# A hybrid RWKV / SSD / attention backbone: the 64x64 triangular inverse of the RWKV mixer starts from 16x16 blocks that VectorE inverts

## The chip, the cores and the metric

The kernel runs on one core of a Trainium2 chip. The metric is the device time of one execution in microseconds (us). The engines are PE (matmul; PEld is its weight load), DVE (VectorE), ACT (ScalarE), POOL (GpSimd) and SP, which here only issues DMAs.

## What is computed

Four layers over 256 context and 256 latent tokens of width 1024 (T = 512): RWKV-7, Mamba-2 SSD, windowed attention, RWKV-7, each followed by a convolutional FFN. The change touches only the two RWKV mixers (layers 0 and 3). Their recurrence, in both directions:

```python
def step(s, inp):
    r_t, w_t, k_t, v_t, kk_t, a_t = inp
    s_kk = jnp.einsum('bhvk,bhk->bhv', s, kk_t)
    s = (s * w_t[:, :, None, :] - s_kk[..., None] * (kk_t * a_t)[:, :, None, :]
         + v_t[..., None] * k_t[:, :, None, :])
    return s, jnp.einsum('bhvk,bhk->bhv', s, r_t)
```

The kernel does it by chunks of 64 tokens. Within a chunk the removals (s_kk) depend on each other, which makes a triangular 64x64 system for each head, chunk and direction; the kernel inverts its unit triangular matrix and then carries the state from chunk to chunk.

## The kernel before

The program is written for each engine by hand; every engine runs its list in its own order and waits on semaphores. `lag` lets DVE have one instruction under way while it issues the next; `vec_last` makes it wait until all that were issued have ended.

Two heads lie on the 128 partitions. A feature tile i (of KD = 8) holds two heads, 8 chunks and two directions; q = 2i + d names tile and direction. The work of a tile is done in two slots, h = 2i + s with s = 0 and 1, each for four of the eight chunks in both directions. `slot_steps` (L2346) writes the order of all engines: element k of a list `inv` (the inverse), then element k of `chain`, then the steps of `beside` with that k. The steps:

- Staging of the next tile, beside: kf, TS, L01, L23, TL, KS, KE, sc0, sc1 (two scans), sub0, sub1, sum1, pr0, pn, ax, ar (on POOL), pr1, pr2, rm, ad, sd, bsum, bs, BV, VT. ad0 and ad1 give the scaled removals of both directions, ar0 and ar1 the decayed ones.
- G: the gram matrix of removals, 8 matmuls of 64x64, copied to NS by ACT; DVE copies its entries next to the diagonal into an identity that ACT wrote (step I), and transposes. R and H: the other grams, masked by DVE into G1R and G2, copied by ACT into BK.
- The inverse grows block by block over the five LEVELS 2, 4, 8, 16, 32. A level is Z (8 matmuls for a direction, from the gram and the inverse so far), an ACT copy to ZB, X (8 matmuls), and a DVE copy under a mask of the level into INV (`x_step`, L3030). Up to level 16, DVE then transposes both directions together (L3035), since the next level needs the inverse and its transpose.
- The chain, one slot later, over the chunks c: W (PE), copy (ACT), U (PE, with the inverse), copy (DVE, L3039), S (PE) and state update (DVE, L3050; its scaled addend comes from ACT, L2807). For each c and both directions these are six elements, W W U U S S.
- P1, P2, P2v, P3: what follows for a finished tile. Slot 16 has only the chain, and matmuls of the output (O) between.

Most matmuls of these steps are recorded at one line of a helper, L2453, those of small ACT copies at L2713. In the trace every fp32 matmul is two records. Before the slots, the six projections run with weights through WR; the staging of tile 0 lies beside the last of them (`STAGED`). SP loads the weights, and after the event sd1 of tile 7 the output weights of parts 2 and 3 (OUT_W), then those of the other parts.

Of the kernel before, what the change touches and what calls it, by code (L numbers as in the profile page):

```python
# [14 lines left out]
P = 128  # L15
D = 1024
KD = D // P
# [5 lines left out]
DEPTH = 4  # L23
# [10 lines left out]
Q = 64  # L34
NQ = T // Q
ORDER_Q = [[0, 1, 2, 3, 4, 5, 6, 7], [3, 2, 1, 0, 7, 6, 5, 4]]
LEVELS = (2, 4, 8, 16, 32)
# [15 lines left out]
HALF_CONST = ["id64", "id64", "pair0", "pair1", "lev2_0", "lev2_1", "lev4_0", "lev4_1", "lev8_0", "lev8_1",  # L53
              "lev16_0", "lev16_1", "lev32_0", "lev32_1"]
# [79 lines left out]
def program(nc, a, out, draft, scratch, layers=range(DEPTH), mixers=True, only=range(DEPTH)):  # L134
    C = Counts(draft)
    ctx = ExitStack()
    with ctx:
# [19 lines left out]
        E2 = sb("E2", 3)  # L157
        def los(l):
            return SEG if l == DEPTH - 1 else 0
# [26 lines left out]
        scratch_stored = sem("scratch_stored")  # L186
        loads_started = sem("loads_started")
# [2127 lines left out]
        NS = [[sub() for _ in range(2)] for _ in range(2)]  # L2315
# [10 lines left out]
        HALF = (slice(0, Q), slice(Q, P))  # L2326

# [18 lines left out]
        def slot_steps(h):  # L2346
# [17 lines left out]
            inv = [("G", both[0], s), ("G", both[1], s), ("R", i, s), ("H", both[0], s)]  # L2364
            for m in range(len(LEVELS)):
                inv += [(k, q, s, m) for k in "ZX" for q in both]
                if m == 0:
                    inv.append(("H", both[1], s))

            beside = []  # L2370
            if s == 0:
                if i + 1 < KD:
                    beside += [(k, n, i + 1) for k, n in (
                        (2, "kf"), (5, "TS"), (10, "L01"), (12, "L23"), (13, "sc0"), (14, "TL"), (14, "KS"), (16, "sub0"),
                        (17, "sc1"), (22, "KE"), (24, "sub1"))]
# [7 lines left out]
            beside.append((5, "Rv", i, s))  # L2383
            if h + 1 < SLOTS:
                beside += [(22 + d, "I", 2 * ((h + 1) // 2) + d, (h + 1) % 2) for d in range(2)]
            steps = [("I", d, 0) for d in range(2)] if h == 0 else []
            for k, step in enumerate(inv):
                steps.append(step)
                if k < len(chain):
                    steps.append(chain[k])  # L2390
                steps += [b[1:] for b in beside if b[0] == k]
            if s == 0 and i:
# [6 lines left out]
                  ("BV", "BVv", "rm0", "ad0", "rm1", "ad1"), ("sd0", "sd1"))  # L2399

        def thread_before(q, s):
            return (q, 0) if s else (q - 2, 1)
# [20 lines left out]
        def rwkv_sp(l):  # L2423
# [18 lines left out]
            parts_sp(f"mo{l}", a["rw_wo"][j], [(m, 0) for m in range(2)])  # L2442
            sp.wait_ge(vec_done, C.at(f"{t}.t{KD - 1}.sd1"))
# [5 lines left out]
        def rwkv_pe(l, lo):  # L2449
# [42 lines left out]
            def grams(q, s):  # L2492
                i, d = q // 2, q % 2
                if q >= 2 or s:
                    q0, s0 = thread_before(q, s)
                    pe.wait_ge(vec_done, C.at(f"{t}.{q0}.xt{s0}{len(LEVELS) - 1}"))
# [740 lines left out]
```

## Time and profile before

| | |
|---|---|
| median of 3 runs | 3686.14 us (3684.2 to 3686.76) |
| the profiled execution, span | 3683.4 us, mean granted TensorE clock 0.994 |
| PE busy | 3603.5 us, 98% |
| PE weight load busy | 2679.8 us, 73% |
| DVE busy | 2601.4 us, 71% |
| ACT busy | 1235.5 us, 34% |
| slots of layer 0 | from 264 to 693 us |
| slots of layer 3 | from 3008 to about 3415 us |

The span goes from the first to the last instruction of the profiled execution and lies 2.7 us under the median. Busy time counts what an engine executes, not its waits. PE's records overlap (matmuls are pipelined), so their rate is read from the distance of their starts. A row of windows gives, for a stretch, its length, each engine's busy time with its number of records, the granted clock and the DMA share.

### The profile page before, as it was taken

What the parts mean: (1) busy time and instruction counts of PE and PEld (TensorE: products, weight loads), DVE (VectorE), ACT (ScalarE), POOL (GpSimd) and SP (SyncE); (2) the same over time, 40 slices, a digit from 0 to 9 for tenths busy, and PEclk for the clock granted to TensorE, in tenths of its full rate; (3) what the DMA queues carried; (4) which work ended last, traced back from release to release, by engine and by line L of the source; (5) the groups of instructions that cost most, each with busy time, mean ns of one, the idle gap of its engine ahead of it and who ended that gap; (6) DMA issues with size and microseconds to landing.
All of it is one profiled execution on the core that took longest, in us unless ns stands there. A gap on an engine that the chain in (4) does not pass through costs nothing. (4 is left out here: it accounts for less than half of the span.)

```text
span 3683.4 us, 86595 instructions
## 1 busy us (share of the span) xinstructions
PE 3603.5 (98%) x34789; PEld 2679.8 (73%) x34789; DVE 2601.4 (71%) x4800; ACT 1235.5 (34%) x2734; POOL 316.4 (9%) x273
## 2 busy tenths in 40 slices
PE   6999999999999999999999999999999999999999
PEld 2449889688877454555887866588876558888887
DVE  7987777489998666563898955479986866776431
ACT  3036665233301434430232014323312046665210
POOL 2011101000000323220000000000001000110000
PEclk8999999999999999999999999999999999999999
DMA  6640000144443233223443520144433620000454
GB/s 204 212 130 4 4 4 16 36 135 129 134 149 102 89 100 103 78 81 97 127 131 120 166 74 25 34 126 135 129 116 105 213 71 4 4 4 15 126 152 134
DMA packets 481450, 351.40 MB, mean 95 GB/s; under 512 B 25280, under 2 KB 450568, under 8 KB 478888
## 3 DMA queue, kind: packets, MB, share of 16 engines
q1 hardware_dynamic: 454632, 235.94, 22.1%
q0 software_dynamic: 26432, 110.07, 8.6%
q8 instruction: 272, 4.46, 0.5%
q14 instruction: 114, 0.93, 0.1%
HBM read 344.76 MB, written 1.18 MB: 94 GB/s over the span
## 5 line engine op out<-in xcount | busy, mean ns | idle before, releaser
L2453 PE MATMUL PS<-WORK 64*64 64x64 f32 (+2 forms) x13088 | 558.9, 223 | 3.9 <-DVE WORK L3030 1.8
L2453 PEld LDWEIGHTS PS<-WORK 64*64 64x64 f32 (+1 forms) x13088 | 473.9, 136 | 72.8 <-ACT WORK L2713 23.9
L267 PE MATMUL PS<-H,WR 128*128 128x512 f32 (+1 forms) x1424 | 477.1, 494 | 0.0
L560 DVE SCALAR_TENSOR_TENSOR WORK<-WORK,SC 128x512 f32<-128x512 f32 x616 | 418.5, 748 | 0.7
L267 PEld LDWEIGHTS PS<-H,WR 128*128 128x128 f32 x1424 | 268.0, 190 | 187.3 <-issue 167.2
L1443 PE MATMUL PS<-BIG,WR 128*128 128x512 f32 (+1 forms) x944 | 329.0, 502 | 5.7 <-DMA WR<-in_rw_wo_dram 1.7
L2713 ACT ACTIVATE WORK<-PS 128x256 f32<-128x256 f32 (+3 forms) x720 | 224.2, 336 | 276.5 <-PE PS L2453 244.9
L1443 PEld LDWEIGHTS PS<-BIG,WR 128*128 128x128 f32 x944 | 176.1, 190 | 133.9 <-issue 112.7
L981 ACT ACTIVATE WORK<-PS 128x512 f32<-128x512 f32 x252 | 134.1, 540 | 328.1 <-PE PS L914 280.0
L540 POOL DMA_DIRECT2D WORK<-in_ada_w_dram x88 | 66.2, 752 | 1861.3 <-DVE WORK L560 1050.8
L914 PE MATMUL PS<-BIG 128*128 128x256 f32 x984 | 223.9, 380 | 0.0
L267 PE MATMUL PS<-WORK,WR 128*128 128x512 f32 (+1 forms) x544 | 211.7, 545 | 1.6 <-DMA WR<-in_rw_wr_dram 1.6
L914 PEld LDWEIGHTS PS<-BIG 128*128 128x128 f32 x984 | 186.0, 190 | 25.1
L914 PE MATMUL PS<-H,BIG 128*128 128x256 f32 x768 | 177.6, 380 | 0.8 <-ACT H L697 0.7
L914 PE MATMUL PS<-BIG,WORK 128*128 128x256 f32 x792 | 176.3, 379 | 0.0
L267 PEld LDWEIGHTS PS<-WORK,WR 128*128 128x128 f32 x544 | 102.0, 190 | 101.7 <-issue 88.3
L1062 DVE SCALAR_TENSOR_TENSOR WORK<-WORK,PV 128x510 f32<-128x510 f32 x252 | 171.7, 745 | 2.3 <-ACT WORK L992 2.3
L3030 DVE COPY_PREDICATED WORK<-K,PS 128x128 f32<-128x128 int32 x320 | 100.3, 324 | 94.1 <-PE PS L2453 91.6
L914 PEld LDWEIGHTS PS<-BIG,WORK 128*128 128x128 f32 x792 | 150.5, 190 | 20.5
L914 PEld LDWEIGHTS PS<-H,BIG 128*128 128x128 f32 x768 | 145.2, 190 | 22.5 <-ACT H L697 3.0
L914 PE MATMUL PS<-H,WR 128*128 128x256 f32 x672 | 150.4, 379 | 0.0
L2453 PE MATMUL PS<-BIG,WORK 64*64 64x64 f32 x1920 | 146.4, 228 | 3.8 <-DVE WORK L3039 2.1
(352 smaller groups left out, 6194.6 us busy)
## 6 DMA issues: line engine op xcount, KB each, us to landing
WORK<-in_ada_w_dram POOLq DMA_DIRECT2D x88, 1024.0 KB, 6.1
WR<-in_ffn_w_in_dram SPq DMA_DIRECT2D x220, 256.0 KB, 2.9
BIG<-in_ffn_w_in_dram SPq DMA_DIRECT2D x132, 256.0 KB, 3.4
WR<-in_ffn_w_out_dram SPq DMA_DIRECT2D x106, 256.0 KB, 2.8
WR<-in_ssd_w_in_dram SPq DMA_DIRECT2D x96, 256.0 KB, 2.9
BIG<-scratch_dram POOLq DMA_DIRECT2D x8, 2048.0 KB, 8.0
BIG<-in_ffn_w_out_dram SPq DMA_DIRECT2D x36, 256.0 KB, 3.3
BIG<-in_ada_w_dram SPq DMA_DIRECT2D x4, 2048.0 KB, 18.2
```

The costliest lines, as they stand in the source:

```text
L267: mm = pe.matmul(outs, WR[:, slot, k, 0:m], rhs(k), start=first and k == 0, stop=last and k == nk - 1)
L540: pool.dma_start(AW[:, 2048 * h:2048 * h + 2048].rearrange("p (k c) -> p k c", k=4), rows(a["ada_w"][l])[:, 4 * h:4 * h + 4, n * 512:n * 5 ...
L560: lag(vec.scalar_tensor_tensor(ACC3[:, s_], w, by, ACC3[:, s_], ALU.mult, ALU.add), label)
L914: mm = pe.matmul(out, lhs(k), rhs(k), start=start and k == 0, stop=stop and k == 3)
L981: s(act.activation(EV[f % 2][:, n0:n0 + n, :], ps[:, 0:n, :], ACT.Copy), lab(f, "e" + bank))
L1062: lag(vec.scalar_tensor_tensor(dst, whole[h][:, :, t // 2:SEG - 1 + t // 2], tap(t, h, f), dst, ALU.mult, ALU.add), lab(f, "cv") if (t, h) ...
L1443: mm = pe.matmul(PS[:, bank, lo:T], WR[:, opened[label], k, :], rhs(8 * r + k), start=r == 0 and k == 0, stop=last and k == nk - 1)
L2453: return pe.matmul(o, lhs, rhs, start=start, stop=stop)
L2713: s(act.activation(dst, src, ACT.Copy), f"{t}.{label}")
L3030: lag(vec.copy_predicated(y, level.bitcast(mybir.dt.int32), PS[:, 3 + d, 4 * Q:4 * Q + P].rearrange("p (c k n) -> p c k n", c=4, n=n)), f" ...
```

## The change

The levels 2, 4 and 8 go, with step G's DVE part and the identities. In their place the 16x16 diagonal blocks are inverted directly, one block on each of the 128 partitions:

- The grams of a tile (both slots' chunks, step GT) are made in the slot before, at k = 12 and 14 of slot (i-1,1); for tile 0 at the end of the staging. For direction 1 the operands are swapped, so that both directions have the same triangle.
- SP stores them to DRAM (four DMAs for a tile, rows of 256 bytes) and, when they have landed, loads them as 128 blocks of 16x16 into BTN: runs of 64 bytes.
- DVE inverts each block in place (step IB, j = 1 to 14 at k = 1 to 14 of slot (i,0)): a product into BTP and an add, with `vec_last` before each.
- SP stores BTN (128 KB), waits, and loads it by rows into XB: again runs of 64 bytes.
- DVE expands XB into INV (step E: k = 19 of slot (i,0) for its half, k = 1 of slot (i,1) for the other): two products with the mask tri16, and one transpose.
- The levels 16 and 32 follow as before on PE, at k = 20, 21, 23, 24 of slot (i,0) and 2, 4, 6, 8 of slot (i,1). The staging steps are laid out anew; sum1, pr0 and pn0 move from s = 1 to s = 0.

```diff
-LEVELS = (2, 4, 8, 16, 32)
+LEVELS = (16, 32)
+BLK = 16
+BLOCK_STRIDE = 128 * (Q + 1)
...
+            more = i + 1 < KD
+            levels = [(k, q, s, m) for m in range(len(LEVELS)) for k in "ZX" for q in both]
+            early, late = [], []
+            for k, step in ((2, ("R", i, s)), (3 - 2 * s, ("H", both[0], s)), (6 - 3 * s, ("H", both[1], s))):
+                early.append((k, *step))
+            late.append((5, "Rv", i, s))
+            at = (20, 21, 23, 24) if s == 0 else (2, 4, 6, 8)
+            early.append((at[0] - 1, "E", i, s))
+            early += [(at[n // 2], *step) for n, step in enumerate(levels)]
             if s == 0:
+                late += [(j_, "IB", i, j_) for j_ in range(1, BLK - 1)]
+                if more:
+                    late += [(k, n, i + 1) for k, n in (
+                        (1, "kf"), (3, "TS"), (9, "L01"), (11, "L23"), (12, "sc0"), (13, "TL"), (13, "KS"), (14, "sub0"),
+                        (15, "sc1"), (18, "KE"), (19, "sub1"), (21, "sum1"), (21, "pr0"), (23, "pn0"))]
                 if i >= 2:
+                    late += [(k, n, i - 2) for k, n in ((15, "P1"), (17, "P2"), (20, "P2e"), (21, "P2v"), (23, "P3"))]
+            elif more:
+                early += [(12, "GT", i + 1, 0), (14, "GT", i + 1, 1)]
+                late += [(k, n, i + 1) for k, n in (
+                    (0, "pn1"), (1, "ax0"), (2, "ar0"), (3, "pr1a"), (3, "ax1"), (4, "pr2a"), (4, "ar1"), (5, "rm0"),
+                    (5, "pr1b"), (6, "ad0"), (7, "pr2b"), (9, "rm1"), (10, "ad1"), (14, "pct"), (15, "VT"), (16, "bsum"),
+                    (17, "bs"), (20, "BV"), (24, "BVv"), (24, "sd0"), (24, "sd1"))]
+            steps = []
+            for k in range(25):
+                steps += [e[1:] for e in early if e[0] == k]
                 if k < len(chain):
                     steps.append(chain[k])
+                steps += [b[1:] for b in late if b[0] == k]
...
 # rwkv_sp
+            wide, narrow = blocks_dram
+            for i in range(KD):
+                for s_ in range(2):
+                    for d in range(2):
+                        sp.wait_ge(act_done, C.at(f"{t}.{2 * i + d}.n{s_}"))
...
+                    for h, hs in enumerate(HALF):
+                        dst = bass.AP(wide.tensor, 8 * s_ * BLOCK_STRIDE + h * (Q * Q + Q),
+                                      [[Q, Q], [BLOCK_STRIDE, 8], [1, Q]])
+                        sp.dma_start(dst, NSALL[hs, s_].rearrange("p d c f -> p (d c) f")).then_inc(
...
+                sp.wait_ge(gram_stored, C.at(f"{t}.t{i}.grams"))
...
+                sp.dma_start(BTN[:, :].rearrange("p (i j) -> p i j", j=BLK),
+                             bass.AP(wide.tensor, 0, [[BLK * (Q + 1), P], [Q, BLK], [1, BLK]])).then_inc(
...
+                sp.wait_ge(vec_done, C.at(f"{t}.t{i}.ib"))
+                sp.dma_start(narrow.rearrange("(p c) -> p c", p=P), BTN[:, :]).then_inc(
...
+                sp.wait_ge(inverse_stored, C.at(f"{t}.t{i}.stored"))
...
+                sp.dma_start(XB.rearrange("p (x j) -> p x j", j=BLK),
+                             narrow.rearrange("(x t j) -> t x j", x=16, j=BLK)).then_inc(
...
             sp.wait_ge(vec_done, C.at(f"{t}.t{KD - 1}.sd1"))
...
 # rwkv_vec
+            def block_inverse(i, j_):
+                if j_ == 1:
+                    vec.wait_ge(blocks_loaded, C.at(f"{t}.t{i}.blocks"))
+                    lag(vec.memset(BTN[:, 0:BLK * BLK:BLK + 1], 1.0))
+                shape = [P, BLK - 1 - j_, j_]
+                below, product = BIJ[:, j_ + 1:BLK, 0:j_], BTP[:, 0:shape[1] * j_].rearrange("p (i j) -> p i j", j=j_)
                 vec_last()
+                lag(vec.tensor_tensor(product, BIJ[:, j_ + 1:BLK, j_:j_ + 1].broadcast_to(shape),
+                                      BIJ[:, j_:j_ + 1, 0:j_].broadcast_to(shape), ALU.mult))
+                vec_last()
+                lag(vec.tensor_tensor(below, below, product, ALU.add), f"{t}.t{i}.ib" if j_ == BLK - 2 else None)
+
+            def expand(i, s_):
+                vec.wait_ge(inverse_loaded, C.at(f"{t}.t{i}.inverse"))
...
+                    lag(vec.tensor_tensor(dst, XBS[:, s_, d].unsqueeze(2).broadcast_to([P, 4, 4, BLK]), keep, ALU.mult))
+                vec_last()
...
+                lag(vec.transpose(half(INVX[:, 0:4:3]), half(INVX[:, 1:3])), f"{t}.{i}.xi{s_}")
```

## Rows read from the trace of the kernel before

**Rows 1.** The page: busy time of each engine, and DMA queue q1.

```profile
PE 3603.5 (98%) x34789; PEld 2679.8 (73%) x34789; DVE 2601.4 (71%) x4800; ACT 1235.5 (34%) x2734; POOL 316.4 (9%) x273
...
q1 hardware_dynamic: 454632, 235.94, 22.1%
```

**Rows 2.** Windows, pairs of slots of layer 0: first line names the columns.

```profile
core 0: us, PE busy (x) PEld busy (x) DVE busy (x) ACT busy (x) POOL busy (x), PEclk, DMA share, GB/s
...
311.50:361.70 50.20, 50.09 (x1490) 46.52 (x1487) 36.61 (x91) 31.00 (x82) 5.96 (x4) 1.00 0.02 4
...
572.50:625.40 52.90, 52.62 (x1494) 47.29 (x1492) 38.87 (x94) 32.05 (x82) 5.92 (x4) 1.00 0.02 4
625.40:670.80 45.40, 44.74 (x1376) 42.66 (x1372) 27.00 (x76) 19.04 (x59) 0.00 (x0) 1.00 0.10 27
```

**Rows 3.** Windows, pairs of slots of layer 3: the first and the last middle one.

```profile
3053.80:3102.80 49.00, 47.84 (x1371) 43.39 (x1368) 34.34 (x90) 30.79 (x81) 4.86 (x4) 1.00 0.02 4
...
3302.90:3352.70 49.80, 48.85 (x1374) 43.83 (x1371) 35.81 (x92) 31.85 (x83) 4.87 (x4) 1.00 0.02 4
```

**Rows 4.** Windows, single slots of layer 0.

```profile
264.00:285.00 21.00, 19.40 (x460) 16.33 (x458) 12.93 (x25) 13.30 (x28) 0.00 (x0) 0.95 0.01 3
285.00:311.50 26.50, 26.50 (x818) 25.56 (x816) 21.30 (x50) 15.41 (x45) 5.96 (x4) 0.98 0.02 4
...
414.60:441.50 26.90, 26.59 (x686) 22.19 (x683) 17.60 (x43) 17.00 (x41) 0.00 (x0) 1.00 0.01 3
441.50:467.20 25.70, 25.70 (x808) 24.76 (x806) 21.19 (x52) 15.33 (x43) 5.95 (x4) 1.00 0.02 5
```

**Rows 5.** Timeline of PE: start us, us, what; a packed stretch and what follows.

```profile
420.68 1.13 PE L2453 MATMUL PS<-K,BIG 64*64 64x64 f32 x32
421.61 1.36 PE L2453 MATMUL PS<-WORK 64*64 64x64 f32 x40
```

**Rows 6.** Groups of DVE instructions by form, pair 414.6 to 467.2 us.

```profile
L3030 DVE COPY_PREDICATED WORK<-K,PS 128x128 f32<-128x128 int32 x20 | 6.2, 325 | 5.4 <-PE PS L2453 5.2
L3035 DVE STREAM_TRANSPOSE WORK<-WORK 128x512 f32<-128x512 f32 x8 | 5.7, 711 | 0.8
L3050 DVE SCALAR_TENSOR_TENSOR WORK<-PS,WORK 128x64 f32<-128x64 f32 x12 | 3.3, 279 | 3.3 <-ACT WORK L2807 2.5 <-PE PS L2453 0.8
L3039 DVE COPY WORK<-PS 128x64 f32<-128x64 f32 x16 | 3.3, 213 | 1.3 <-PE PS L2453 1.3
...
L3006 DVE COPY_PREDICATED WORK<-K,PS 128x256 f32<-128x256 int32 x5 | 2.1, 427 | 0.0
...
L2996 DVE TENSOR_TENSOR BIG<-BIG 128x512 f32<-128x512 f32 x3 | 2.1, 693 | 0.3
L3008 DVE STREAM_TRANSPOSE WORK<-WORK 128x256 f32<-128x256 f32 x4 | 1.8, 445 | 0.4
```

**Rows 7.** Groups of ACT instructions by form, the same pair.

```profile
L2713 ACT ACTIVATE WORK<-PS 128x256 f32<-128x256 f32 x20 | 7.6, 382 | 5.1 <-issue 2.6 <-PE PS L2453 2.1 <-ACT WORK L2713 0.4
...
L2713 ACT ACTIVATE WORK<-PS 128x64 f32<-128x64 f32 x16 | 3.4, 219 | 1.4 <-PE PS L2453 1.3
```

**Rows 8.** Timeline of DVE: a copy, and a transpose that waits for its end.

```profile
426.56 0.28 DVE L3030 COPY_PREDICATED WORK<-K,PS 128x128 f32<-128x128 int32 x1
426.94 0.71 DVE L3035 STREAM_TRANSPOSE WORK<-WORK 128x512 f32<-128x512 f32 x1
```

**Rows 9.** Groups of DVE instructions by form, whole span: the smallest frequent one.

```profile
L500 DVE TENSOR_TENSOR MOD<-PS,PV 128x8 f32<-128x8 f32 x48 | 7.9, 164 | 28.9 <-PE PS L577 25.0 <-PE PS L378 3.4
```

**Rows 10.** DMA issues: KB each and median us from issue to landing.

```profile
WR<-in_rw_wv_dram SPq DMA_DIRECT2D x32, 256.0 KB, 2.8
...
scratch_dram<-BIG POOLq DMA_DIRECT2D x1, 128.0 KB, 2.2
```

**Rows 11.** DMA queues, 116 to 122 us: packets, MB, share of 16 engines.

```profile
q1 hardware_dynamic: 2112, 0.52, 45.9%
```

**Rows 12.** Windows of 4 us in slot (0,0); the clock is the third number from the end.

```profile
278.00:282.00 4.00, 2.87 (x92) 2.65 (x88) 3.69 (x7) 1.32 (x4) 0.00 (x0) 1.00 0.01 4
282.00:286.00 4.00, 4.00 (x87) 3.92 (x84) 2.04 (x6) 2.40 (x9) 0.00 (x0) 0.59 0.00 0
```

**Rows 13.** Timeline of PE in the second of these windows.

```profile
283.40 1.14 PE L2453 MATMUL PS<-BIG,H 64*64 64x64 f32 x16
284.29 0.46 PE L2453 MATMUL PS<-BIG,WORK 64*64 64x64 f32 x4
```

More of the change, by code:

```diff
@@ L131, in getname, with program @@
     return sem if isinstance(sem, str) else sem.name
-def program(nc, a, out, draft, scratch, layers=range(DEPTH), mixers=True, only=range(DEPTH)):
+def program(nc, a, out, draft, scratch, blocks_dram, layers=range(DEPTH), mixers=True, only=range(DEPTH)):
     C = Counts(draft)
@@ L157, in program @@
         E2 = sb("E2", 3)
+        BTN = sb("BTN", BLK * BLK)
+        BTP = sb("BTP", 64)
         def los(l):
@@ L2314, in program @@
         sub = lambda: work(4 * Q).rearrange("p (c f) -> p c f", c=4)
-        NS = [[sub() for _ in range(2)] for _ in range(2)]
+        NSALL = work(16 * Q).rearrange("p (s d c f) -> p s d c f", s=2, d=2, c=4)
+        NS = [[NSALL[:, s_, d] for s_ in range(2)] for d in range(2)]
         ZB = [sub() for _ in range(2)]
@@ L2326, in program @@
         HALF = (slice(0, Q), slice(Q, P))
+        INVX = INV.rearrange("p d h c f -> p (d h) c f")
+        XB = work(BLK * BLK)
+        XBS = XB.rearrange("p (s d c j) -> p s d c j", s=2, d=2, c=4)
+        BIJ = BTN[:, :].rearrange("p (i j) -> p i j", j=BLK)
         PROJ = (("k", 2), ("w", 1), ("a", 4), ("r", 0), ("g", 5), ("v", 3))
@@ L2398, in program @@
                   ("ax0", "ax1", "pct", "pr0", "ar0", "ar1", "VT"), ("pr1a", "pr1b", "pr2a", "pr2b", "bsum", "bs"),
-                  ("BV", "BVv", "rm0", "ad0", "rm1", "ad1"), ("sd0", "sd1"))
-        def thread_before(q, s):
-            return (q, 0) if s else (q - 2, 1)
+                  ("BV", "BVv", "rm0", "ad0", "rm1", "ad1"), ("GTA", "sd0", "sd1"))
         def second(d, n):
@@ L2664, in output, with first_grams @@
                     done(last, f"out{m}")
-            staging = {"L01": l01, "L23": l23, "KS": ks, "VT": vt, "BV": bv}
+            def first_grams(n):
+                for s_ in range(2):
+                    grams(n, s_)
+            staging = {"L01": l01, "L23": l23, "KS": ks, "VT": vt, "BV": bv, "GTA": first_grams}
             before_unit = [None, None]
@@ L2781, in vt, with grams, first_grams @@
                 copy(VTK[n % 2], PS[:, 7, :], f"t{n}.vt")
-            def grams(q, s_):
-                act.wait_ge(pe_done, C.at(f"{t}.{q}.gt{s_}"))
-                if q >= 2:
-                    act.wait_ge(pe_done, C.at(f"{t}.{q - 2}.z{s_}{len(LEVELS) - 1}"))
-                copy(NS[q % 2][s_].rearrange("p c f -> p (c f)"), PS[:, 3 + q % 2, 4 * Q:], f"{q}.n{s_}")
+            def grams(i, s_):
+                for d in range(2):
+                    q = 2 * i + d
+                    act.wait_ge(pe_done, C.at(f"{t}.{q}.gt{s_}"))
+                    if i:
+                        act.wait_ge(pe_done, C.at(f"{t}.{q - 2}.z{s_}{len(LEVELS) - 1}"))
+                        act.wait_ge(gram_stored, C.at(f"{t}.t{i - 1}.grams"))
+                    copy(NS[d][s_].rearrange("p c f -> p (c f)"), PS[:, 3 + d, 4 * Q:], f"{q}.n{s_}")
+            def first_grams(n):
+                for s_ in range(2):
+                    grams(n, s_)
             def grams_k(q, s_):
@@ L2847, in rwkv_act @@
                         stage_first(staging, u)
-            run({**staging, "I": identity, "G": grams, "H": grams_k, "Z": z_step, "W": chain_w, "S": chain_s, "YE": y_end,
+            run({**staging, "GT": grams, "H": grams_k, "Z": z_step, "W": chain_w, "S": chain_s, "YE": y_end,
                  "P1": post1, "P2": post2, "P2e": post2e})
@@ L3226, in build @@
         scratch = nc.dram_tensor("scratch_dram", (64, T), F32, kind="Internal").ap()
-        counts = program(nc, args, out, draft, scratch, **OPTIONS)
+        blocks_dram = [nc.dram_tensor(f"blocks{n}_dram", (size,), F32, kind="Internal").ap()
+                       for n, size in enumerate((16 * BLOCK_STRIDE, P * BLK * BLK))]
+        counts = program(nc, args, out, draft, scratch, blocks_dram, **OPTIONS)
         return nc, arrays, counts
```

123 lines of the change are left out of this document (61 added, 62 removed), and 3 rows, old and new, of the table beside.

## The prediction, made before the changed kernel ran

> **What bounds the kernel now.** I read the page's engine row first: PE is busy 98% of the span and DVE 71% [rows 1]. But an average over the whole span decides nothing, since the change touches only the two RWKV mixers. So I cut both into slots, with the start of each slot's first gram copy as the mark. A feature tile i has two slots, (i,0) and (i,1), which I call a pair. In layer 0 the six middle pairs take (625.4 - 311.5)/6 = 52.3 us each [rows 2], in layer 3 (3352.7 - 3053.8)/6 = 49.8 us [rows 3]. In one middle pair slot (i,0) has 26.9 us with PE busy 26.6 and DVE 17.6; slot (i,1) has 25.7 us with PE busy 25.7 and DVE 21.2 [rows 4]. PE is the bound in both slots, but DVE has less room than the page suggests: in slot (i,1) only 4.5 us are free. DMA is almost idle there (share 0.02 [rows 2]), so no weight traffic will disturb the new transfers.
>
> **What is removed.** Three of five levels go. A level is Z and X for two directions, 8 matmuls each, and the trace has two records for each matmul, so a slot loses 3 x 2 x 2 x 16 = 192 records. In a packed stretch 32 records start within 421.61 - 420.68 = 0.93 us, 29 ns each [rows 5]. That is 5.6 us of PE for a slot, 11.2 us for a pair, about 180 us for 32 slots. If PE stayed the bound, this would be the gain. DVE loses, for a pair, 12 of 20 copies at 0.325, 6 of 8 transposes at 0.711, four gram copies at 0.427 and four transposes at 0.445: 3.9 + 4.3 + 1.7 + 1.8 = 11.7 us [rows 6]. ACT loses 12 copies of 0.38 [rows 7] and the four identity copies; it was not the bound and I give this no time.
>
> **What is added on DVE.** The block inverse is 14 steps of two dependent instructions over (15-j)j elements, 40 on average. A DVE instruction of 8 elements takes 164 ns [rows 9], one of 512 takes 693 [rows 6], so 1.05 ns an element, and 40 elements cost 0.20 us. Every instruction waits for its predecessor to have ended. In the trace such a pair (copy at 426.56 for 0.28, transpose at 426.94) leaves 0.10 us [rows 8]. So 28 x 0.30 + 0.3 (memset) = 8.7 us, once for a pair, all in slot (i,0). The nearest rows bound it: with overlap at the gap it would be 28 x 0.23 = 6.5 us, with 0.33 us a step 9.5 us. The two expansions cost 2 x (2 x 0.43 + 0.71 + 0.1) = 3.3 us for a pair. DVE's busy time for a pair thus falls only from 38.8 (17.6 + 21.2) [rows 4] to about 36, and with the forced gaps it is the same as before. DVE is no less loaded, and two steps (sum1, pr0) move from slot (i,1) to slot (i,0), 1.4 us.
>
> **What is added in series.** This decides. The tile's grams are now stored to DRAM, read back by blocks, inverted, stored again and read back again, and DVE waits in its own order at both returns. The shape is: 128 KB at 64 bytes, 2048 packets, 128 for each of 16 DMA engines, for both loads. No row has such a load. A 256 KB load of 512-byte packets lands in 2.8 us, and a 128 KB store in 2.2 us [rows 10]. In the stretch that loads 256-byte rows the queue's 2112 packets took 45.9% of 16 engines in 6 us, 21 ns each [rows 11]; over the whole run a packet of 519 bytes took 22.1% x 16 x 3683 us / 454632 = 28.6 ns [rows 1]. The line through both gives 16 ns for 64 bytes, so 128 x 16 = 2.1 us on a base of 2.0 us: 4.1 us. The bounds are 3.4 us (11 ns) and 5.6 us (28 ns, a packet of 512 bytes). The page "DMA: Bandwidth & Descriptors" of the Trainium skill (section on bandwidth measured) has a floor of about 10.5 ns a packet, which gives an estimate of 3.3 us; no run here shows it. The same page says that transfers under 512 bytes are read, modified and written, which could lengthen the gram stores; no row shows that either.
>
> **The loop of a pair**, from the start of slot (i,1) round to the next one; each term follows the one before, because DVE runs in order:
> A. To the last gram. PE can start the next tile's grams (k = 12 in the slot's list) only after ad1 (k = 10). DVE until then has: two G2 and one G1R 2.0, expansion 1.7, four level copies and a transpose 2.1, seven chain steps 1.6, six staging steps 4.6, gaps 0.8, and about 2 us of waiting for the slot's first PE results: 15. The first grams (0.9) and the copies for the second bring it to 16.4 us. Bounds 14 and 18.
> B. First trip: second grams and copies 1.6, two issues of the stores 0.5, landing 2.7, load 4.2: 9.0 us. Bounds 8 and 10.5. It runs beside the last two chunks of the chain, which alone need 5 to 6 us (a chunk costs W, copy, U, copy, S, update: PE 64 records or 1.9 us, and with copies of 0.22, 0.21 and 0.28 us [rows 6, 7] and handovers 2.6 us), VT, BV and 3 us of BVv, sd0, sd1. I get 8.9 us of such work, so the trip is only just covered: a stall of 0 to 2 us.
> C. The inverse. With 8.7 us come nine chain steps, G2 twice, G1R and a scan, all on DVE: 14.2 us. PE's work there fits under it. Bounds 12.2 and 15.
> D. Second trip: store 2.2, load 4.1, two handovers: 6.6 us from the last step of the inverse to the expansion. Bounds 5.8 and 8. Some 3 us of DVE work (sub0, the second scan, three chain steps) lie beside it; the other 3.5 us are an empty wait, for DVE and soon for PE, as the remaining chain steps and both levels stand behind the expansion.
> E. Expansion 1.7, then Z, copy, X, copy, transpose, and again, mixed with sub1, sum1, pr0, P2v and P3: 10 us.
> To E comes the clock. Where PE had slackened to 92 records in 4 us with 1.1 us idle, the granted clock of the next 4 us was 0.59, between its levels of 1.2 and 2.4 GHz [rows 12], and 16 records started over 0.89 us, 56 ns each [rows 13], twice the packed rate. The wait in D is longer than that. The 64 records and more behind it at half the rate cost 2 us. E is 12 us; bounds 8.5 and 14.
>
> Sum: 16.4 + 9.0 + 14.2 + 6.6 + 12.0 = 58.2 us against 52.3, +5.9. Layer 3 has 2 to 3 us less DVE work in a pair (34.3 to 35.8 against 36.6 to 38.9 [rows 2, 3]), so 56.0 against 49.8, +6.2. Six middle pairs each: 35 + 37 = 72 us. **The ends** are dearer. Slot (0,0) has no chain to lie beside the trips: 10.0 + 11.9 (inverse, G2, G1R, scan) + 6.6 + 8.0 + 2.0 (clock) = 38.5 against 21.0 us [rows 4]; slot (0,1) falls from 26.5 [rows 4] to about 24.7. The last pair is 13.5 + 6.6 + 9.7 + 19.5 = 49.3 against 45.4 [rows 2]. Together +19.6, 39 us for both layers. Total +112 us.
>
> The queues: on SP the loads of wo parts 2 and 3 and all later ones now stand behind tile 7's second trip, about a slot later than sd1 had let them go; they are used only after slot 15, so another slot of some 20 us covers them, and without that cover the cost would be their 5 us, twice. ACT's gram copy waits for the store of the tile before, a pair ago: nothing. GpSimd's steps do not depend on the new transfers.
>
> The span of 3683.4 us is 2.7 under the median of 3686.1. So 3686.1 + 112 = 3798.
>
> **Rivals.** (1) PE stays nearly the bound and the change is faster: the trips are covered and the inverse steps overlap. With the low ends of A to E a pair is 48.5 us, 3.8 and 3.5 less, 44 us for twelve, and the ends cost 10: 3652. It begins where a pair falls under 52.3 - 3.3 = 49 us, since the ends must be paid too. For it: 11.2 us of PE work go. Against it: DVE's work does not shrink and the two trips are in its order. 0.15. (2) The clock stays low through slot (i,0). Its 686 records [rows 4] less 192 and 32 grams are 462; at 56 ns they are 26 us and bind with the wait; 4 us more a pair, 16 pairs: 3862. "TensorE: Matmul & The Clock Gate" (HAM oscillation) of the Trainium skill has a kernel whose waits for DMA in every tile brought the clock down every time; the trace has one such fall at a slot with little work [rows 12], in agreement. 0.15. (3) 64-byte packets or small stores are far dearer, 2.5 us a trip: 5 us a pair, about 80 us: 3878. 0.10.
>
> **How the numbers follow.** The forecast 3798 has 0.56, with its own range of 3740 to 3850. The rivals have 0.15, 0.15 and 0.10, an even end 0.04. Twelve middle pairs with all bounds at one end would span 3652 to about 3910; I leave out the outer parts: 3665 to 3885. A measurement can tell about 0.2%, 7 us. Faster 0.16, same 0.04, slower 0.80.
>
> **What would show it.** DVE waiting for the BTN load at the first inverse step: 0 to 2 us; for XB at the expansion: 3 to 4 us, 16 times, with PE idle behind it. Inverse steps 0.30 us apart. Landing of both block loads near 4 us. Clock of slot (i,0) below 1. PE busy in a pair some 11 us less. I am wrong if pairs are under 50 us, or if the waits for XB are absent.

## The result, and the profile after

The changed kernel takes 3799.8 us (median of 4 runs, 3793.1 to 3802.1) against 3686.5, a ratio of 1.030, interval [1.029, 1.032]: slower by 113 us. The forecast was 3798. A total can be right by luck, so each term is looked up below. The page's engine and queue rows of the changed kernel, beside [rows 1]:

```profile
span 3797.0 us, 74155 instructions
PE 3544.7 (93%) x28645; PEld 2589.1 (68%) x28645; DVE 2571.5 (68%) x4944; ACT 1160.2 (31%) x2478; POOL 310.2 (8%) x273
...
q1 hardware_dynamic: 556776, 250.40, 23.8%
```

PE has exactly 6144 records less, 32 slots of 192. Yet its busy time falls by 59 us only, not by the nominal 180, since the records that stay now take longer: six middle pairs of layer 0 hold 47.3 us of PE work each, where it was 52.1 and 11 less were forecast. PE's share falls from 98% to 93%. No engine is full: the mixers are bound by a path through several of them.

I mark the pairs by the first expansion of each tile. Four rows of the timeline of DVE (start us, us, engine, line; in brackets the idle time before and what ended it) are the marks of tiles 1 and 7 in layer 0 and in layer 3:

```profile
344.06 0.76 DVE L3073 TENSOR_TENSOR WORK<-WORK,K 128x256 f32<-128x256 f32 x2 [2.40 <-issue]
...
693.25 0.76 DVE L3073 TENSOR_TENSOR WORK<-WORK,K 128x256 f32<-128x256 f32 x2 [3.56 <-DMA WORK<-blocks_dram]
...
3143.48 0.76 DVE L3073 TENSOR_TENSOR WORK<-WORK,K 128x256 f32<-128x256 f32 x2 [2.17 <-issue]
...
3478.43 0.90 DVE L3073 TENSOR_TENSOR WORK<-WORK,K 128x256 f32<-128x256 f32 x2 [3.54 <-DMA WORK<-blocks_dram]
```

(693.25 - 344.06)/6 = 58.2 us a pair in layer 0, where [rows 2] gave 52.3 and the forecast was 58.2; (3478.43 - 3143.48)/6 = 55.8 in layer 3, against 49.8 [rows 3] and a forecast of 56.0. Twelve middle pairs cost 35 + 36 = 71 us more. The spans differ by 113.6, so 42 us are left for the ends of the two layers; 39 were forecast. (A layer's ends are its first slot pair, its last one and what lies around them.)

Inside one pair, the timeline of DVE shows where the inverse begins and how it ends:

```profile
499.13 0.07 DVE L3057 MEMSET BTN<- 128x16 f32 x1
499.30 0.18 DVE L3061 TENSOR_TENSOR BTP<-BTN 128x14 f32<-128x14 f32 x1
499.58 0.18 DVE L3064 TENSOR_TENSOR BTN<-BTN,BTP 128x14 f32<-128x14 f32 x1
...
513.16 0.17 DVE L3064 TENSOR_TENSOR BTN<-BTN,BTP 128x14 f32<-128x14 f32 x1
...
517.91 0.76 DVE L3073 TENSOR_TENSOR WORK<-WORK,K 128x256 f32<-128x256 f32 x2 [2.15 <-issue]
```

The timeline of SP's queue in the same pair (the four gram stores, the load of the blocks, the store of the inverses, the load by rows), and the table of DMA issues (KB each, median us to landing), which answers to [rows 10]:

```profile
487.85 3.46 SPq L2463 DMA_DIRECT2D blocks_dram<-WORK  x4
493.19 0.37 SPq L2468 DMA_DIRECT2D BTN<-blocks_dram  x1
513.36 0.34 SPq L2472 DMA_DIRECT2D blocks_dram<-BTN  x1
515.08 0.36 SPq L2477 DMA_DIRECT2D WORK<-blocks_dram  x1
```

```profile
blocks_dram<-WORK SPq DMA_DIRECT2D x64, 128.0 KB, 2.5
...
BTN<-blocks_dram SPq DMA_DIRECT2D x16, 128.0 KB, 2.8
blocks_dram<-BTN SPq DMA_DIRECT2D x16, 128.0 KB, 1.7
WORK<-blocks_dram SPq DMA_DIRECT2D x16, 128.0 KB, 2.8
```

The memset at 499.13 has no bracket: the blocks had landed at 493.19 + 2.8 = 496.0, so the first trip is hidden with 3 us to spare. The second trip is not: last step done at 513.33, expansion at 517.91, and DVE stands 2.15 us. The bracket names "issue" there because the profile shows no DMA landing in that idle time; the load issued at 515.08 lands at 517.9 by its 2.8 us, so that is what it waits for. The rows of DVE's waits say the same of the whole run (us, times, longest):

```profile
DVE WORK L3118 <- ACT WORK L2860: 35.4, 25, 2.4
DVE WORK L3073 <- issue: 27.4, 12, 3.0
...
DVE BTN L3057 <- DMA BTN<-blocks_dram: 17.0, 2, 8.8
DVE WORK L3073 <- DMA WORK<-blocks_dram: 12.4, 4, 3.6
```

All 16 tiles wait for the second trip, 39.8 us; only the first tile of each layer waits for the first trip. The clock at the levels, which answers to [rows 12], in the windows (columns as in [rows 2]):

```profile
459.00:471.90 12.90, 11.12 (x214) 9.68 (x216) 8.32 (x18) 3.99 (x9) 0.00 (x0) 0.74 0.01 1
517.90:530.90 13.00, 10.00 (x223) 8.98 (x225) 8.15 (x17) 4.11 (x10) 0.00 (x0) 0.87 0.01 3
577.10:590.00 12.90, 9.94 (x258) 8.51 (x254) 9.61 (x20) 6.18 (x16) 0.00 (x0) 0.98 0.01 3
```

The fall is not the same in every pair. From expansion to expansion of the same tile, the middle pairs of layer 0 have granted clocks of 0.70 to 0.98, four of six at 0.74 or below, and those of layer 3 of 0.55 to 0.72. Around this pair the clock is 1.00 during the inverse, low at the levels, and low once more about the grams of the next tile:

```profile
459.00:465.00 6.00, 4.28 (x94) 4.31 (x96) 3.60 (x8) 1.40 (x3) 0.00 (x0) 0.72 0.00 0
482.00:488.00 6.00, 3.76 (x90) 3.77 (x92) 4.09 (x10) 0.93 (x3) 0.50 (x1) 0.79 0.00 0
499.10:504.00 4.90, 4.40 (x135) 4.29 (x132) 3.24 (x16) 2.47 (x4) 0.00 (x0) 1.00 0.02 5
```

PE's row at the start of the levels, 3.13 us idle ahead of it:

```profile
460.72 3.40 PE L2490 MATMUL PS<-WORK 64*64 64x64 f32 x72 [3.13 <-DVE WORK L3076]
```

### The profile page after: what moved, and what is told of

Its sections match the earlier page's. It is cut to its first block and busy times, and to the rows that moved or that the text cites. A ratio compares the mean times of both kernels' runs of the same rounds, so it can differ in the third digit from the quotient of the medians.

```text
span 3797.0 us, 74155 instructions
## 1 busy us (share of the span) xinstructions
PE 3544.7 (93%) x28645; PEld 2589.1 (68%) x28645; DVE 2571.5 (68%) x4944; ACT 1160.2 (31%) x2478; POOL 310.2 (8%) x273
## 5 line engine op out<-in xcount | busy, mean ns | idle before, releaser
L2490 PE MATMUL PS<-WORK 64*64 64x64 f32 (+2 forms) x6944 | 406.9, 252 | 72.6 <-DVE WORK L3076 56.2
L2490 PEld LDWEIGHTS PS<-WORK 64*64 64x64 f32 (+1 forms) x6944 | 320.3, 158 | 126.3 <-issue 67.6
L2767 ACT ACTIVATE WORK<-PS 128x64 f32<-128x64 f32 (+2 forms) x528 | 163.5, 327 | 442.0 <-PE PS L2490 372.0
L2490 PEld LDWEIGHTS PS<-BIG,WORK 64*64 64x64 f32 x1920 | 104.8, 141 | 140.8 <-DVE WORK L3107 79.7
```

Of the source, the lines that this page charges most:

```text
L2490: return pe.matmul(o, lhs, rhs, start=start, stop=stop)
L2767: s(act.activation(dst, src, ACT.Copy), f"{t}.{label}")
```

## The experiments

All ratios are to the kernel before. Where I give a pair, it is the mean of the six middle ones of layer 0 and then of layer 3, read as above; the kernel before has 52.3 and 49.8, the changed one 58.2 and 55.8. Theory A is the account of the prediction: DVE's order runs in series through inverse, second trip and levels.

### The second trip taken away, and doubled

In the first kernel the store of the inverses and the load by rows are left out and XB is a constant, so the result of the mixer is not the reference's.

```diff
-                sp.dma_start(narrow.rearrange("(p c) -> p c", p=P), BTN[:, :]).then_inc(
...
-                sp.wait_ge(inverse_stored, C.at(f"{t}.t{i}.stored"))
...
-                sp.dma_start(XB.rearrange("p (x j) -> p x j", j=BLK),
...
+            v(vec.memset(XB, 0.0))
...
-                vec.wait_ge(inverse_loaded, C.at(f"{t}.t{i}.inverse"))
```

> The changed kernel without the second trip through DRAM (store of BTN, load of XB): the expansion reads a constant XB and waits for nothing but its own engine, so the inverse that goes on is not the right one. Theory A (the time lies in one series: chain and staging, inverse steps on DVE, second trip, levels): DVE's waits for XB (16, 40 us in all by the profile) go, and with them part of the fall of the clock behind them: 3735 to 3762 us. Rival T (the trips through DRAM are the cost, both of them, and the second alone is worth its whole 4.6 us and more): 3700 or less. Rival S (the trip is hidden; the waits only moved): 3790 or more.

Measured: 3731.2 us, 1.013 [1.011, 1.014]. Pairs 54.7 and 50.6. 68.6 us less than the changed kernel, 4.3 us a tile.

In the second one SP makes the whole trip twice in a row, and DVE waits for the second one.

```diff
+                sp.wait_ge(inverse_stored, C.at(f"{t}.t{i}.stored0"))
...
+                sp.dma_start(XB.rearrange("p (x j) -> p x j", j=BLK),
...
+                sp.wait_ge(inverse_loaded, C.at(f"{t}.t{i}.inverse0"))
+                sp.dma_start(narrow.rearrange("(p c) -> p c", p=P), BTN[:, :]).then_inc(
```

> The changed kernel with the second trip made twice in a row (store, load, store, load), everything else as it is. Theory A: nothing is left to lie beside it, so each of 16 tiles is longer by a whole trip, 4.6 us, and the clock may fall further: 73 to 100 us more, 3873 to 3900. Rival S (half of it is covered by other work): 3830 or less.

Measured: 3867.5 us, 1.050 [1.048, 1.051]; 67.7 us more, 4.2 us a tile. Pairs 62.7 and 60.3. DVE's waits for XB grow from 39.8 us to:

```profile
DVE WORK L3080 <- DMA WORK<-blocks_dram: 30.6, 4, 8.0
...
DVE WORK L3080 <- issue: 81.5, 12, 7.7
```

112.1 us in place of 39.8, 4.5 us a tile more, and the time grows by 4.2. Two opposite changes give nearly the same price for a trip, but it is made up differently. The added trip is all wait: nothing is left to lie beside it, and the level stretches are no longer than before (12.7 us in the middle pairs of layer 0, against 12.5). In the kernel without the trip the visible waits alone, 39.8/16 = 2.5 us a tile, don't make up the 4.3. The rest comes with the clock. The stretch of the levels, from expansion to expansion of the same tile, is 1.4 us shorter in the middle pairs of layer 0 and 2.0 in layer 3; in layer 0 five of the six such windows stand at 1.00, in layer 3 five of six at 0.89 or 0.90. PE's row has the same 72 records as above in 2.48 us, not 3.40:

```profile
391.40:402.80 11.40, 9.53 (x232) 7.79 (x232) 8.28 (x19) 5.64 (x13) 0.00 (x0) 1.00 0.01 3
```

```profile
449.45 2.48 PE L2480 MATMUL PS<-WORK 64*64 64x64 f32 x72 [0.61 <-DVE WORK L3066]
```

2.5 us of waiting and 1.4 to 2.0 us at the levels behind it: that is what the second trip costs. Both kernels missed their interval on the fast side, the first by 4 us, the second by 5. The rivals "hidden" and "half hidden" fall, and so does Rival T with 3700 or less.

### The steps of the inverse

Only steps 1 and 14 are left; the other 12 are not computed.

```diff
-                late += [(j_, "IB", i, j_) for j_ in range(1, BLK - 1)]
+                late += [(j_, "IB", i, j_) for j_ in (1, BLK - 2)]
```

> The changed kernel with only the steps j = 1 and 14 of the block inverse (12 of 14 left out, 24 DVE instructions a tile; the blocks are not inverted). Theory A: the steps lie in the series at 0.30 us an instruction, 7.4 us a tile, 16 tiles: about 118 us less, less what another wait takes over: 3685 to 3715 us. Rival T (trips are the cost, the steps lie beside PE's work): 3770 or more. Rival C (the low clock is the cost): the steps count for little, 3750 or more.

Measured: 3768.5 us, 1.022 [1.021, 1.024]: 31 us less, where Theory A wanted 85 to 115. A clear miss. Pairs 56.2 and 54.2, 2.0 and 1.6 less. The number lies in the range of Rival C, and just short of that of Rival T; the filler kernels below test what the clock is worth. The segment from the memset to the last step shrinks from 14.2 us to 12.8 (492.46 to 505.24), though 24 instructions of 0.30 us are gone. The timeline of DVE in this kernel shows what lay under them:

```profile
492.46 0.07 DVE L3057 MEMSET BTN<- 128x16 f32 x1
...
496.35 0.52 DVE L3118 SCALAR_TENSOR_TENSOR WORK<-PS,WORK 128x64 f32<-128x64 f32 x2 [2.04 <-ACT WORK L2860]
...
501.32 0.52 DVE L3118 SCALAR_TENSOR_TENSOR WORK<-PS,WORK 128x64 f32<-128x64 f32 x2 [2.46 <-ACT WORK L2860]
...
504.47 0.23 DVE L3107 COPY WORK<-PS 128x64 f32<-128x64 f32 x1 [1.50 <-PE PS L2490]
...
505.07 0.17 DVE L3064 TENSOR_TENSOR BTN<-BTN,BTP 128x14 f32<-128x14 f32 x1
```

DVE now stands for ACT: L2860 is the scaling of the state by the decay, the second addend of the state update, and ACT's order puts it behind a table load (1.28 us) and behind the gates of the next tile (1.27 us, which wait for PE). In the run's waits this entry is 77.5 us, against 35.4 in the changed kernel. A second chain, 12.8 us long, lies right under DVE's 14.2. The steps are in series, as the prediction said, but what they cost beyond the next bound is small.

### Is that floor ACT's order?

The scaling is issued two steps earlier, on ACT alone; nothing else differs.

```diff
-            run({... "W": chain_w, "S": chain_s, ...})   # ACT
+            run({... "W": chain_w, "U": chain_s, ...})
```

> The changed kernel with ScalarE's scaling of the state (the second addend of the state update, L2860) issued two steps earlier in each round of the chain, ahead of the table load and the gates that now stand in front of it; nothing else differs. Theory A: the two waits of VectorE for that addend lie inside the inverse's segment (two waits of 2.0 to 2.5 us per pair, seen plainly once 24 of the inverse's steps were gone); in the changed kernel the steps fill most of that time, so the chain under them is the floor at 12.8 us against 14.2: lifting it alone gains only what VectorE still waits for it, 35.4 us in the whole kernel of the changed one, of which some is behind other work: 3770 to 3795. Theory P (the steps in series are the whole cost of the segment, no floor lies under them): within 5 us of 3800. Theory N: ScalarE's copy for the second direction comes 0.3 us later in each round, and the chain pays 16 rounds of it: 3805 to 3840.

Measured: 3775.2 us, 1.025 [1.023, 1.026]: 24.6 us less, inside the interval of Theory A. Pairs 56.5 and 54.3. The segment is 13.1 us (490.74 to 503.87), and DVE's waits for ACT at this instruction are gone from the table, in whose place stand (the whole of what is left of them):

```profile
DVE WORK L3118 <- PE PS L2490: 28.5, 49, 1.7
DVE WORK L3118 <- ACT BIG L2767: 1.3, 1, 1.3
```

So ACT's order was part of the path in the changed kernel too, about 1.5 us a tile. In the pair shown above DVE stands for this addend twice, 1.64 us at 491.73, beside the first trip, and 0.83 us at 502.67, inside the inverse. The prediction had said that ACT was not the bound and gave it no time.

### The clock

Four filler matmuls stand on PE ahead of the levels of slot (i,0), where PE waits for the expansion. They write a free part of bank 3 that nobody reads.

```diff
+            def fill(i, s_):
+                pe.wait_ge(act_done, C.at(f"{t}.{2 * i}.n1"))
...
+                for _ in range((4, 0)[s_]):
+                    mm(PS[:, 3, 0:256], const("ident"), K[:, 0:256])
```

> The changed kernel with 4 useless matmuls of 256 columns in front of the levels of slot (i,0) only (1.7 us at full clock; PE waits 3.1 us there); none in slot (i,1), where those of the run before had waited for DVE and stood in the way of the chain. Theory A: the clock is up when the levels start and they take up to 2 us less, 3775 to 3790 us. Rival N (the clock's fall costs nothing here, since DVE sets the levels' pace): within 5 us of the changed kernel's 3800.

Measured: 3768.0 us, 1.021 [1.020, 1.023]: 32 us less by doing more, 2.0 us a tile on average and 7 us better than its interval. Timeline of PE and windows of this kernel:

```profile
452.83 2.25 PE L2492 MATMUL PS<-K 128*128 128x256 f32 x8
455.90 2.48 PE L2492 MATMUL PS<-WORK 64*64 64x64 f32 x72 [0.82 <-DVE WORK L3085]
```

```profile
400.00:413.00 13.00, 11.28 (x308) 10.22 (x307) 8.36 (x19) 7.02 (x14) 2.53 (x2) 1.00 0.01 3
459.00:472.00 13.00, 11.28 (x305) 10.12 (x304) 8.36 (x19) 6.86 (x14) 2.54 (x2) 1.00 0.01 3
```

The same 72 records of the levels take 2.48 us here and 3.40 in the changed kernel, and the clock stays at 1.00 in these two stretches, which there had 0.74. In layer 3 three of the six middle tiles still have 0.73 to 0.86. The gain is uneven too. The stretch of the levels is 1.3 us shorter in the middle pairs of layer 0 and 1.7 in layer 3, and 3.0 to 3.4 in the first and the last tile of each layer: 31 us over the 16 tiles. Whole middle pairs are only 0.7 and 1.3 us shorter (57.5 and 54.5): of the 25.6 us between the two profiled spans 12 lie there and 13 at the ends of the layers. The page "TensorE: Matmul & The Clock Gate" of the Trainium skill (HAM oscillation) describes a wait in every tile that brings the clock down each time; this run agrees. The 2 us a tile that the prediction had put in for it, worked out from [rows 12, 13], are right as a mean over the 16 tiles; in the middle pairs they are 1.3 and 1.7.

An earlier form had six fillers there and five more in slot (i,1), behind k = 9, where they had to wait for DVE's last level copy:

> The changed kernel with useless matmuls of 256 columns into a free part of bank 3, placed where PE waits: 6 in front of the levels of slot (i,0), 5 behind k = 9 of slot (i,1), 2.6 and 2.1 us. They change no result. They test what the clock costs. Theory A: the clock stays up and the levels behind it take about 2 us less in a tile: 3765 to 3785 us. Rival C (the low clock is most of the loss): 3730 or less. If PE did not really have that time free, the filler costs: 3810 or more.

Measured: 3807.2 us, 1.033 [1.031, 1.034], 7 us more than the changed kernel: neither the gain of Theory A nor quite the loss of 3810 or more. The row shows why:

```profile
484.67 3.95 PE L2491 MATMUL PS<-K 128*128 128x256 f32 x10 [2.39 <-DVE WORK L3106]
```

PE runs its list in order: these fillers waited 2.4 us and worked 4 us ahead of the chain. The level stretches of that kernel are nearly as short as in the one above (on average 11.7 and 11.0 us in the middle pairs of the two layers, against 11.2 and 11.1 there and 12.5 and 12.8 in the changed kernel), and slot (i,1) lost it again. In these two kernels filler paid where it ran inside a wait, and cost where it ran behind one.

### The inverse on GpSimd

The same 28 instructions and the memset, issued by GpSimd; SP waits for GpSimd.

```diff
+            def block_inverse(i, j_):        # rwkv_pool
+                if j_ == 1:
+                    pool.wait_ge(blocks_loaded, ...)
+                    g(pool.memset(...))
+                g(pool.tensor_tensor(product, ..., ALU.mult))
+                g(pool.tensor_tensor(below, below, product, ALU.add), ...)
...
-                sp.wait_ge(vec_done, C.at(f"{t}.t{i}.ib"))
+                sp.wait_ge(pool_done, C.at(f"{t}.t{i}.ib"))
```

> The changed kernel with all 28 instructions of the block inverse on GpSimd instead of DVE (it has no work in slot (i,0)), in the same places of its list. Run with two steps has shown 12.8 us from the memset to the end of step 14 where the whole inverse has 14.2: the chain, with ACT's scaled addends behind table loads, lies right under DVE. Theory A2 (chain and second trip set the slot once DVE is relieved): GpSimd starts when the blocks land, about 3 us before DVE does now, and needs about 0.4 us an instruction, so that it ends 2 to 4 us earlier: 3730 to 3770 us. Rival G (GpSimd needs 0.55 us or more an instruction): its steps end later than DVE's and it is 3810 or more. Rival D (DVE's load is what sets the pair): the whole 8.7 us a tile come off, 3670 or less.

Measured: 3729.0 us, 1.011 [1.010, 1.013]: 71 us less than the changed kernel, 1 us below its interval, and the whole computation is there. Pairs 52.7 and 51.1. The timeline of GpSimd, with the first and the last of the inverse:

```profile
475.95 0.12 POOL L2929 MEMSET BTN<- 128x16 f32 x1 [13.37 <-DMA BTN<-blocks_dram]
...
481.74 0.29 POOL L2932 TENSOR_TENSOR BTP<-BTN 128x56 f32<-128x56 f32 x1
482.10 0.30 POOL L2934 TENSOR_TENSOR BTN<-BTN,BTP 128x56 f32<-128x56 f32 x1
...
486.21 0.22 POOL L2934 TENSOR_TENSOR BTN<-BTN,BTP 128x14 f32<-128x14 f32 x1
```

An instruction of 56 elements takes 0.29 us there and 0.22 on DVE, but the whole inverse takes 10.5 us (475.95 to 486.43) and not 14.2, since nothing of DVE's chain stands between its steps, and it starts as soon as the blocks have landed instead of 3 us later. Both together put the second trip beside the chain: in the middle pairs of layer 0 the expansion no longer waits, and in layer 3 three of six wait 0.5 to 0.9 us. This is the remedy for a serial step in an ordered engine: not a faster engine, one with nothing else in its queue.

### The new order with no inverse at all

Gram stores, both trips and all steps are left out; XB is a constant.

> The changed kernel without gram stores, both trips and all steps of the block inverse (XB is a constant); levels 16 and 32, expansions and the new order of the steps stay. It shows what the order alone gives with 11.2 us less PE work a pair and nothing in its place. Theory A2 (the two slots are bound by their chains: slot (i,1) by ad1, grams, two chunks; slot (i,0) by chain, ACT and the levels at its end): 3650 to 3710 us, far from the 3506 that PE's saving would give. Rival D (DVE's and DMA's additions eat the whole gain): 3560 or less.

Measured: 3672.9 us, 0.996 [0.994, 0.997]. Pairs 51.7 and 48.8. This is what this order of steps, as laid out, gives if the inverse were free: 14 us, of the 180 us of PE work taken away. The rest had gone before the first transfer is paid for. By the waits it went to the chain: DVE's waits in this kernel are for PE at the chain's copies (L3079), and for ACT's addend (L3090), as in the kernel with two steps:

```profile
DVE WORK L3079 <- PE PS L2463: 162.6, 127, 3.9
...
DVE WORK L3090 <- ACT WORK L2832: 76.9, 39, 2.5
```

### Towards a version that beats both

Four kernels build on the inverse on GpSimd. First, ACT's addends earlier as well:

> The inverse on GpSimd (as in the run before that measured 3729) and ScalarE's addends two steps earlier. Theory A: with the steps gone from VectorE its waits of 2.04 and 2.47 us per pair for the addends stand open, and 14 pairs give back 3 to 4 us each: 3675 to 3700. Theory P (these waits only cover TensorE's and the gates' own order, and come back at the next handover): 3715 to 3730.

Measured: 3725.9 us, 1.011 [1.010, 1.013], 3 us less. The rival is right: the pairs of layer 0 go from 52.7 to 51.4, those of layer 3 from 51.1 to 52.0, where the expansion now stands 1.1 to 1.4 us in every middle pair. What was worth 25 us with the inverse on DVE is worth almost nothing here. Then the two products SD*K moved behind the grams' operands (the products of the removals, now first, get a wait of their own for ACT):

```diff
-                    ... (4, "pr2a"), ... (7, "pr2b"), (9, "rm1"), (10, "ad1"), ...
+                    ... (9, "rm1"), (10, "ad1"), (11, "pr2a"), (11, "pr2b"), ...
```

> As the one above, with the two products SD*K (L3030, 0.69 us each) moved on VectorE from slot steps 4 and 7 of slot (i,1) to step 11, behind the products that the grams wait for. Theory A: in that stretch VectorE works without a pause, TensorE stands 2.6 us for it, and behind the grams VectorE stands 3.8 us: 1.4 us per pair less, 15 to 22 us below the run above. Theory P (the grams wait for GpSimd's products and not for VectorE): within 5 us of the run above.

Measured: 3710.0 us, 1.007 [1.005, 1.008], 16 us less, inside the interval. DVE had worked without a pause ahead of the grams and stood 2.2 to 4.4 us behind them in the middle pairs, and stands 1.0 to 2.5 us there now. But the middle pairs are only 0.4 and 0.6 us shorter (51.0 and 51.4), 6 us in all; the other 10 lie outside them, and no run tells why. Then expansion and levels of slot (i,0) two steps earlier on top:

```diff
-            at = (20, 21, 23, 24) if s == 0 else (2, 4, 6, 8)
+            at = (18, 19, 21, 22) if s == 0 else (2, 4, 6, 8)
```

> As the one above, and the expansion and levels of slot (i,0) two steps earlier (steps 17 to 22 in place of 19 to 24): with the inverse on GpSimd the blocks are back about 2 us before VectorE expands them. Theory A: the levels then lie under more of the chain and end before the next slot starts: another 5 to 20 us less. Theory W (the load of the inverses ends after step 17): VectorE waits for it with the chain's copies behind it, and 10 to 30 us are lost against the run above.

Measured: 3736.0 us, 1.014 [1.012, 1.015]: 26 us more. The size is Theory W's, its mechanism isn't: DVE's waits for XB, those put down to the DMA and to "issue" together, are 46 us here and 44 in the kernel above. Pairs are 52.1 and 53.4, against 51.0 and 51.4. In layer 3 the clock is lower. The six middle pairs there, this kernel first and the one above second:

```profile
3096.80:3417.28 320.48, 264.79 (x5892) 231.69 (x5892) 170.55 (x420) 156.15 (x392) 76.11 (x198) 0.85 0.12 20
3083.45:3391.90 308.45, 256.80 (x5892) 224.37 (x5892) 171.62 (x420) 153.77 (x391) 75.32 (x198) 0.89 0.12 21
```

```profile
3225.00:3305.00 80.00, 67.89 (x1510) 57.63 (x1507) 44.14 (x106) 42.68 (x102) 20.08 (x58) 0.89 0.10 18
```

The same 5892 records keep PE busy 8 us longer, and it stands idle 4 us longer. In layer 0 the clock is nearly the same (0.96 and 0.97), and of the 7 us more 6 are idle time of PE. That PE runs dry at the end of the slot, and the clock falls for it, is my reading of these rows and was not tested.

Last, the first tile. In the kernel with 3710 us, the distance from the first scan of layer 0 to that of layer 3 is 2742.3 us against 2739.2 before; from there to the end it is 747.5 against 723.7. What is still lost lies in layer 3, 10 us in its middle pairs and 14 at its ends. The first tile's way (grams, trip, steps, trip) has no chain beside it, 12.6 us of empty DVE, so this kernel makes tile 0's grams one projection unit earlier and inverts tile 0 on DVE.

> As the run with the late products (3710), and the first tile of each RWKV layer otherwise: its removal and decay products stand ahead of its other products, its transposed grams are made one projection unit earlier (behind v's unit 6 in place of 7), and its inverse runs on VectorE, two steps per slot step, as in the changed kernel; tiles 1 to 7 stay on GpSimd. In the run before, VectorE stood 12.6 us in slot (0,0) until the first tile's blocks were back, and the grams stood behind unit 7's 7.1 us. Theory A (the first tile's way is a serial path: grams, trip, 28 steps, trip): 7 us from the earlier grams and 2 to 3 us from VectorE's 0.30 us steps against GpSimd's 0.36 to 0.43, in both layers: 3710 - 18 to 22 = 3688 to 3692, the same as the kernel before. Theory G (ScalarE's gates of the next tile, which end 14 us after the slot starts, bind the first slot as soon as the blocks come earlier): 3695 to 3705. Theory B (the clock, low in the first slot, rises earlier as well): below 3686.

Measured: 3704.5 us (5 runs), 1.005 [1.003, 1.006]; 5 us less, not 20. ACT's second copies of the grams end at 253.2, but the timeline of SP's queue shows the stores at 261.18:

```profile
250.49 10.59 SPq L256 DMA_DIRECT2D WR<-in_rw_wo_dram  x3
261.18 1.36 SPq L2463 DMA_DIRECT2D blocks_dram<-WORK  x2
```

SP had the next weights in front, whose buffers the projection frees only at its end. The stores waited 8 us in a queue behind transfers that had nothing to do with them, and went out when they had in the changed kernel (261.24), so the earlier grams gave nothing in layer 0. The time lies in the range of Theory G, but its mechanism does not show: the expansion at 284.56 waits 1.50 us for XB, and the gates had ended at 283.6. None of the versions that compute the whole beats the kernel before; the best is 0.5% slower. Whether this order of the queue would have given the missing 15 us was not tried.

## Why the prediction was right

**The structure** held: the two RWKV mixers, DVE's order, pairs as the unit. Middle pairs came as forecast, 58.2 and 55.8 us. The rivals fell. PE does not stay the bound (share 93%). The clock is 1.00 through the inverse and low at the levels, the end of slot (i,0), and not through the whole slot; only slot (0,0) has that, with 0.50 from the inverse on. And 64-byte packets are not dear. Of the signs named beforehand, the steps 0.30 us apart, the hidden first trip and the 16 waits for XB came; the waits are 2.1 to 3.6 us, 2.5 on average, and not 3 to 4, the loads land in 2.8 us and not near 4, and PE's work in a pair falls by 4.8 and 4.4 us and not by 11, since the clock is lower.

**A** (16.4 us forecast): slot start at 470.0, second grams at 487.93, 17.9 us. Short by 1.5.

**B** (9.0, stall 0 to 2): the trip took 8.1 us (487.85 to 496.0), and the work beside it 11.2 (487.9 to 499.13) and not 8.9, so it is hidden in all middle pairs. A and B together are 29.1 us against 25.4. In B half of the 11.2 us is idle time of DVE: 3.6 us for PE at the chain's copies and updates, 1.6 for ACT's addend, 0.5 for its own last product. The prediction had counted the handovers of the chain, but too few of these waits, and ACT's not at all.

**C** (14.2): 14.2 (499.13 to 513.33), with steps of 0.20 us and 0.10 between, as worked out from [rows 6, 8, 9]. The number is exact, but that ACT presses there too was left out: a chain with ACT's addends lies 1.4 us under it (two-steps kernel), and partly on it: DVE stands 0.8 us for an addend inside the segment, and 24.6 us were regained by their order alone.

**D** (6.6): 4.6. With B this is the most mis-sized term: I took 4.1 us for a load of 64-byte packets and 2.2 for the store, and they measured 2.8 and 1.7. My line through 29 and 21 ns to 16 ns a packet was too dear, and so was the lower bound of 3.4 us, whose 11 ns a packet stood in no row. The empty wait is 2.5 us and not 3.5. The price of the trip is measured twice, 4.3 us a tile without it, of which 1.4 to 2.0 is the time at the levels that E lists, and 4.2 for another.

**E** (12.0, of it 2 for the clock): 11.0 (459.00 to 469.97). The filler confirms that the clock costs time here, 32 us for 16 tiles; in the middle pairs it is 1.3 and 1.7 us at the levels, of which 0.7 and 1.3 reach the pair.

**Sum**: 29.1 + 14.2 + 4.6 + 11.0 = 58.9 for this pair, 58.2 forecast. A and B were 3.7 too low, D and E 3.0 too high. The pair owes its match to errors of opposite sign. A, C and E lay inside their bounds; B, with 11.2 us against 8 to 10.5, and D, with 4.6 against 5.8 to 8, did not.

**The ends** (39): 42, differently spread, and the match is luck. Slot (0,0) takes 30.8 us (264.1 to 294.9) and not 38.5: 2.9 of the 8.2 us of the first trip lie ahead of it, beside the last projection, so that part takes 5.3 us and not 10.0, and the second trip again takes 4.6 and not 6.6. Slot (0,1), up to the next memset at 324.68, takes 29.8 us and not 24.7, which is the shortfall of A and B once more. From layer 0's first scan to layer 3's, the changed kernel takes 56.6 us more, 35 of them in the middle pairs: slot (0,0) has 9.8 of the other 21.6 and slot (0,1) 3.3, so 8.5 came in the last pair and around it, where 3.9 were forecast; no run separates them.

## What to carry to other kernels

Work taken off the busiest engine is worth only what the next path allows: run the kernel with the new part left out (here 14 us of 180) before costing the new part. A wait for DRAM in an ordered engine's list costs its idle time and, where TensorE stands with it, the clock behind it, here 1.4 to 2.0 us on top of 2.5; give it to an engine with an empty queue, and look at what its transfers stand behind on their own queue. When one term of a path is cut, ask at once which engine's order is next, since it may lie only a microsecond below.

## What the runs showed of the hardware

- A 128 KB load of 64-byte packets from DRAM lands in 2.8 us, as does a 256 KB load of 512-byte packets. If the first 1.9 us are the same (2.8 less 32 packets at 28.6 ns), it is 0.9 us for 128 packets, an estimate of about 7 ns each. The page "DMA: Bandwidth & Descriptors" of the Trainium skill (bandwidth measured) gives about 10.5 ns a packet for its smallest transfer, issued from GpSimd; this estimate lies below it, with a base that no run here separates. Stores of 256-byte rows landed in 2.5 us, of 1 KB rows in 1.7.
- GpSimd's dependent instructions of 14 to 56 elements took 0.21 to 0.30 us, with 0.08 between; single ones took more, up to 1.18 us. The two of 0.59 and 0.72 us in the pair shown (at 477.70 and 478.37) lie beside two products of DVE of 128x512 elements (477.40, 1.57 us for both). That the two engines disturb each other is read from this alone and was not tested.
- Four filler matmuls of 256 columns, 2.25 us in a wait of about 3, held the clock of the levels at 1.00 in ten of sixteen tiles, where the kernel without them has 0.50 to 0.98.
